# Sixteen residual additions of the second tile moved from VectorE to GpSimd

### What is the reference?

```python
h = rms_norm(x, ln_mix_pre)
proj = h @ w_in
gate_b, gate_c, u, v = split(proj)
y_conv = rms_norm_plain(gate_b * short_conv_causal(gate_c * u, conv_w))     # per head
y_pool = rms_norm_plain(multiscale_pool_causal(v) @ pool_w) * pool_scale    # per group
mix_out = concat(y_conv, y_pool) @ w_out
x = x + rms_norm(mix_out, ln_mix_post)          # the residual chain of this study
hf = rms_norm(x, ln_ffn_pre)
ff = (silu(hf @ w_gate) * (hf @ w_up)) @ w_down
x = x + rms_norm(ff, ln_ffn_post)
```

### Which lines change?

The addition of x to each scaled chunk of the second tile (par 1) is now a `tensor_tensor` of GpSimd, `add_x1`, with a completion count of its own. VectorE keeps the scaling. ScalarE's square, VectorE's later scaling `chain_xf` and SyncE's store wait for GpSimd's count where they waited for VectorE's. On GpSimd's queue the sixteen additions stand in the order of `STD_PLAN`, and the `done` call that issues the two loads into the buffers of f=0 stands behind the additions of m=10.

```diff
@@ in build_program
-        mm, ac, dv = count("mm_done"), count("act_done"), count("vec_done")
+        mm, ac, dv, gp = count("mm_done"), count("act_done"), count("vec_done"), count("pool_done")
...
@@ -457,6 +457,11 @@
             t = Tt[(3, 6)[(i // 2) % 2]][:].bitcast(BF16)
             return t[:, (i % 2) * TT:(i % 2 + 1) * TT]
 
+
+        def x1_wait(q, p, par, i):
+
+            made = dv if par == 0 else gp
+            q.wait_ge(made.sem, made.at("x1", p, par, i))
 
         def tensor_program(q):
             def bank(*key, keep=False):
@@ -1070,7 +1075,7 @@
             def chain_sq(p, par, i):
                 if i >= 4:
                     q.wait_ge(mm.sem, mm.at("cst", p, par, i - 4))
-                q.wait_ge(dv.sem, dv.at("x1", p, par, i))
+                x1_wait(q, p, par, i)
                 act(AF.Square, csq(i), xs(i, par), ("x1_sq", p, par, i))
 
             def chain_rsqrt(p, par):
@@ -1487,6 +1492,8 @@
                 if i + 1 < KC:
                     q.wait_ge(ac.sem, ac.at("e", "out", p, par, i + 1))
                     chain_scale(p, par, i + 1)
+                if par == 1:
+                    return
                 q.wait_ge(x_in[par][i // 2].sem, x_in[par][i // 2].at("x", 2 * p + par, i // 2, "r"))
                 q.wait_ge(dv.sem, dv.at("ms", p, par, i))
                 tt(xs(i, par), mov(i), xs(i, par), ALU.add, ("x1", p, par, i))
@@ -1860,6 +1867,12 @@
                 q.dma_start(out=yT[2 * p + par][:, 2 * n:2 * n + 2, :], in_=ffv2(par, n), accum_op=ALU.add).then_inc(
                     y_out[n].sem, y_out[n].landed(("y", p, par, n)))
 
+            def add_x1(p, i):
+
+                q.wait_ge(x_in[1][i // 2].sem, x_in[1][i // 2].at("x", 2 * p + 1, i // 2, "r"))
+                q.wait_ge(dv.sem, dv.at("ms", p, 1, i))
+                q.tensor_tensor(out=xs(i, 1), in0=mov(i), in1=xs(i, 1), op=ALU.add).then_inc(gp.sem, gp.tick(("x1", p, 1, i)))
+
             gone = set()
             done()
             load_pw(0)
@@ -1877,7 +1890,11 @@
                 for h in range(2):
                     for i in range(8):
                         done(("out", p, h, i))
-                done(std_unit(p, 0, 0, 0), std_unit(p, 0, 0, 1))
+                for m in range(1, 8 * STD_P + 1):
+                    for i in STD_PLAN[m][2]:
+                        add_x1(p, i)
+                    if m == 10:
+                        done(std_unit(p, 0, 0, 0), std_unit(p, 0, 0, 1))
                 for f in STD_F[1]:
                     done(std_unit(p, 1, f, 0), std_unit(p, 1, f, 1))
                 for n in range(NG):
@@ -1907,7 +1924,7 @@
                 q.dma_start(out=xs2(n, where), in_=xt[t][:, 2 * n:2 * n + 2, :]).then_inc(c.sem, c.landed(ev))
 
             def store_x1(p, par, n):
-                q.wait_ge(dv.sem, dv.at("x1", p, par, 2 * n + 1))
+                x1_wait(q, p, par, 2 * n + 1)
                 c = x1_out[par][n]
                 q.dma_start(out=yT[2 * p + par][:, 2 * n:2 * n + 2, :], in_=xs2(n, par)).then_inc(c.sem, c.landed(("x1", p, par, n)))
 
```

More of the change, by code:

```diff
@@ L283, in build_program @@
         consts_in, poolw_in, halo_in = count("consts_in"), count("poolw_in"), count("halo_in")
-        every = [mm, ac, dv, *unit_in, *x_in[0], *x_in[1], *x1_out[0], *x1_out[1], *x1_back, *y_out, *y_end, *chunk_in.values(), *next_in, *rs_io, *conv, *yp_out, *yp_back[0], *yp_back[1],
+        every = [mm, ac, dv, gp, *unit_in, *x_in[0], *x_in[1], *x1_out[0], *x1_out[1], *x1_back, *y_out, *y_end, *chunk_in.values(), *next_in, *rs_io, *conv, *yp_out, *yp_back[0], *yp_back[1],
                  consts_in, poolw_in, halo_in]
```

### What did one profiled run look like?

The page is one execution under the profiler, slowest core; times in us unless marked ns, Lnnn a source line. Parts: engine busy times, 40 slices in busy tenths (PEclk is TensorE's granted clock), DMA queues, the critical chain, the costliest instruction groups (busy, mean ns, idle before and its releaser), DMA issues.

```text
span 2437.0 us, 31361 instructions; the slowest of 8 cores (2427.3 to 2437.0 us)
## 1 busy us (share of the span) xinstructions
PE 2362.5 (97%) x11226; PEld 1068.0 (44%) x11226; DVE 1297.4 (53%) x1945; ACT 655.5 (27%) x1200; POOL 141.7 (6%) x253
## 2 busy tenths in 40 slices
PE   6999999999999999999999999999999999999995
PEld 2444444444444444444444444444444444444442
DVE  5766546556465546333567772654545454543236
ACT  2333444133333221011223334432222222211111
POOL 0000000000000000000010000000000000000001
PEclk9999999999999999999999999999999999999998
DMA  9799668679898554766696636856445454456647
GB/s 212 121 133 127 216 227 169 128 126 146 132 157 131 100 89 98 143 141 224 189 159 118 121 100 233 212 136 108 87 87 89 88 89 88 74 120 138 209 150 138
DMA packets 71401, 338.32 MB, mean 139 GB/s; under 512 B 7888, under 2 KB 10192, under 8 KB 48720
## 3 DMA queue, kind: packets, MB, share of 16 engines
q0 software_dynamic: 36112, 241.71, 55.0%
q1 hardware_dynamic: 35136, 94.60, 12.1%
HBM read 464.73 MB, written 65.54 MB: 218 GB/s over the span
## 4 chain that ended last, share of the span: by engine, by line
PE 87%; DMA 5%; DVE 4%; issue 2%; ACT 1%; DVEq 0%; POOL 0%; SPq 0%; ACTq 0%; POOLq 0%
PE bank L74 87%; DMA unit<-wst_dp 4%; DVE XG L80 1%; DVE unit L80 1%; DVE F L86 1%; DVE F L80 1%; DVE XG L86 1%; DMA unit<-wst_in 0%; DMA F<-xt 0%; DVE tt L80 0%; ACT tt L77 0%; ACT F L77 0%; POOL unit L92 0%; DVEq L71 0%; ACT L77 0%
## 5 line engine op out<-in xcount | busy, mean ns | idle before, releaser
L74 PE MATMUL bank<-XG,unit 128*128 128x512 bf16 x8032 | 1766.2, 380 | 23.0 <-DVE XG L80 8.4
L74 PEld LDWEIGHTS bank<-XG,unit 128*128 128x128 bf16 x8032 | 784.3, 98 | 978.5 <-issue 42.5
L77 ACT ACTIVATE tt<-bank 128x512 f32<-128x512 f32 (+2 forms) x593 | 352.7, 596 | 1109.9 <-PE bank L74 955.0
L74 PE MATMUL bank<-F,unit 128*128 128x512 bf16 x2512 | 557.7, 379 | 3.0 <-DMA unit<-wst_dp 1.7
L74 PEld LDWEIGHTS bank<-F,unit 128*128 128x128 bf16 x2512 | 245.3, 98 | 300.8 <-issue 6.2
L80 DVE TENSOR_TENSOR unit<-unit 128x1024 bf16<-128x1024 bf16 (+1 forms) x480 | 304.5, 670 | 73.6 <-DMA unit<-wst_dp 41.3
L80 DVE TENSOR_TENSOR bank<-bank,tt 128x512 f32<-128x512 f32 x152 | 106.3, 700 | 341.4 <-PE bank L74 341.4
L80 DVE TENSOR_TENSOR tt<-bank,tt 128x512 f32<-128x512 f32 x134 | 92.2, 690 | 185.6 <-PE bank L74 185.6
L80 DVE TENSOR_TENSOR F<-bank,tt 128x512 bf16<-128x512 f32 (+1 forms) x144 | 99.3, 691 | 116.5 <-PE bank L74 97.8
L80 DVE TENSOR_TENSOR tt<-tt 128x512 f32<-128x512 f32 (+1 forms) x150 | 103.4, 690 | 103.9 <-ACT tt L77 94.3
L77 ACT ACTIVATE tt<-F 128x512 bf16<-128x512 f32 (+1 forms) x147 | 90.4, 628 | 248.5 <-DVE F L80 208.7
(11 more groups left out here) (51 smaller groups left out, 527.8 us busy)
## 6 DMA issues: line engine op xcount, KB each, us to landing
unit<-wst_gu POOLq DMA_DIRECT2D x92, 1024.0 KB, 10.2
unit<-wst_in POOLq DMA_DIRECT2D x32, 1024.0 KB, 14.3
unit<-wo_bf POOLq DMA_DIRECT2D x32, 1024.0 KB, 8.4
unit<-wst_dp POOLq DMA_DIRECT2D x32, 896.0 KB, 10.0
unit<-wq_bf POOLq DMA_DIRECT2D x16, 1024.0 KB, 8.4
F<-xt SPq DMA_DIRECT2D x55, 256.0 KB, 6.9
F<-xt SPq DMA_DIRECT2D x27, 512.0 KB, 11.4
XG<-xt SPq DMA_DIRECT2D x21, 512.0 KB, 12.1
```

What stands on the lines that cost most here:

```text
L74: return self.engine.matmul(out, **kw) if self.engine is not None else Nothing()
L77: return self.engine.activation(**kw) if self.engine is not None else Nothing()
```

### How fast was the old version?

| | |
|---|---|
| time, median of 3 runs | 2440.57 us (2439.04 to 2502.69) |
| span of the profiled execution, slowest core | 2437.0 us |
| spans of the 8 cores | 2427.3 to 2437.0 us |
| TensorE (PE) busy | 2362.5 us, 97% |
| VectorE (DVE) busy | 1297.4 us, 53% |
| ScalarE (ACT) busy | 655.5 us, 27% |
| GpSimd (POOL) busy | 141.7 us, 6% |
| granted TensorE clock, mean | 0.991 to 0.994 |

### Faster or slower?

New time over old: 1.0076, so slower.

The changed kernel takes 1.0076 times the time of the kernel before (95% interval 1.0065 to 1.0088). On the median before of 2441.0 us that is 18.6 us more, about 2460 us. Some executions of every kernel take longer, with the cores of one die or of both at a lower granted clock; ratios leave them out, and as the profiled execution of the changed kernel is one of them (cores 0 to 3), its rows are read on core 5, of the other four. With the kernel before, too, core 5 is used where the two are subtracted. Core 5 took 2434.3 us before and 2451.5 after.

What follows compares the result with a forecast made beforehand. TensorE, busy 97% of the span, was taken to set the end, so its stalls add in full. 2440.6 + 11 for late weight loads + 8 for slower GpSimd additions gave about 2460 us, range 2448 to 2476.

Steps and rivals of the forecast that it cites:

- Moving the additions off VectorE buys nothing: Second tile's residual chain, each pass: sixteen additions of 0.69 us leave VectorE, whose additions already keep up with the column sums.
- The floor of the sum: Third f's two weight loads, behind additions 0 to 10: landing 6 to 9 us late, then about 4; about 11 us.
- Slower additions make the loads some 4 us later: GpSimd's queue: at twice VectorE's time, with waits for scalings in places, addition 10 ends some 4 us later.
- Another 8 us from that: Both passes: later addition 10 and column sums stalling TensorE a little before, passed on once per pass; 8 us more.
- The price from a page: GpSimd's two-input addition: the skill's reference puts it at 1.96 times VectorE's; no trace showed it yet.
- The sum of 2452 us by that ratio alone: Whole kernel: with the reference's 1.96 alone, the time would stay near the floor, 2452 us.
- The way to no loss at all: Additions keep VectorE's pace, loads land in 8.5 us in both passes, 1 us late each: 2443 us; no separate chance given.

### Why was the prediction right, and where its steps were off?

The prediction was 2460 us (2448 to 2476), and the measured ratio of 1.0076 (1.0065 to 1.0088) on 2441.0 us gives the same. The main cause of the loss is that two weight loads start late: GpSimd's queue issues them behind eleven additions, and TensorE runs into them. With the additions kept on GpSimd but the two loads issued behind the fifth and the seventh of them, the ratio fell from 1.0076 to 1.0031 and TensorE waited for no such load. With the additions back on VectorE and the two loads held until nearly the same offset, the stretch of the first pass from the start of the second tile's residual chain to the second weight unit of the third group of gate/up products took 44.4 us; it is 43.8 in the changed kernel and 31.3 in the kernel before.

That the sum came out to the microsecond is in part luck. It had 11 us for the wait alone, which measured 12.9, and 8 us for the slower additions on top, which came to 5.7: one term was short by 1.9 and the other long by 2.3.

- **Moving the additions off VectorE buys nothing.** Right: TensorE waited for no addition there before, only 0.8 us for ScalarE and 0.2 for a scaling. It took no work off VectorE either, which the prediction didn't see: VectorE was busy 1297.5 us before and 1301.8 after, on the same core, since its scalings slowed down while GpSimd added: in one pass the sixteen additions of 0.69 us went and the scalings took some 12 us more.
- **The floor of the sum: the loads behind the eleventh addition, even with additions at VectorE's pace, cost 11 us.** Right in mechanism and nearly in size. With the additions on VectorE and just this wait put in, the kernel took 1.0053 times as long, 12.9 us, and TensorE waited 7.7 and 5.0 us in the two passes; 6 to 9 and about 4 were forecast. What the floor left out is that both loads are then issued at once, and the second landed after 18.1 us where the longest before was 16.8. In the second pass of that kernel the granted clock fell behind the wait, and TensorE reached the second unit 0.8 us after its load had landed (1626.51 against 1608.7 + 17.0).
- **Slower additions make the loads some 4 us later.** Right: in the changed kernel the eleventh addition ended 23.7 us after the matmul that starts the chain (418.67 against 394.97), before 20.0 (414.53 against 394.55). The reason was only half seen. The ninth addition, made while VectorE stood idle, took 1.27 us, 1.8 times VectorE's 0.69; the first nine started 1.67 us apart, as they and VectorE's scalings slowed each other down.
- **Another 8 us from that: the later loads, and stalls of the column sums before them.** Too much, and the stalls were no part of it. 18.6 was measured, 12.9 of it with the wait alone, so 5.7 is left. The traces give about as much: the two stretches grew by 22.3 us in place of 15.7, and with the wait alone the granted clock was still low behind the first one, which took 1.7 us more. TensorE did wait for the squares, 2.2 us in each pass, but this added nothing: the wait for the first load follows, 4.8 and 4.4 us, and would have been longer by as much. With the slower additions alone, the loads early, the kernel lost 7.6 us; with the late loads alone it lost 15.9 (its interval is 7 to 25 us) and the two stretches grew by 23.7, where they grew by 22.3 in the changed kernel. So the two losses don't add up: the squares cost time only where the loads are early.
- **The price from a page.** The Trainium skill's GPSIMD Engine Reference, section Performance versus the Vector engine, puts a two-input addition at 1.96 times VectorE's, for 2048 elements. The trace bears this out for 512: 1.8 by the durations (1.27 against 0.69), 2.0 by the distance from one start to the next where VectorE's scaling stood still (1.23 against 0.61). The sum of 2452 us by that ratio alone came out 8 us low: it had neither the slowing of the two engines by each other, which made the loads 3.1 us later than with the wait alone, nor the second load's landing after 17 to 19.5 us.
- **The way to no loss at all.** It needed additions at VectorE's pace and loads that land in 8.5 us. In the changed kernel's two passes the two loads landed after 11.5 and 19.5, and 11.1 and 16.8 us on core 5, and the additions were slower, so it didn't come about.

### What carries over to other kernels?

An engine with 6% of busy time isn't free if its queue also issues the loads: before work is put on it, look where its issues stand, and keep each issue ahead of work that it doesn't depend on. Here that one reordering took the loss from 18.6 to 7.6 us. The rest stays: the slower additions hold up the squares and the column sums on TensorE, and the engine that was relieved wasn't what TensorE waited for. Waits in one stretch don't add up either: what counts is the one that ends last, here the second load's, and a smaller wait or a slow row ahead of it cost nothing. Moving two-input additions from VectorE to GpSimd can leave VectorE just as busy when both work at the same time.

### What did the runs show of the hardware that wasn't expected?

**VectorE and GpSimd slowed each other down.** VectorE's scalings reading two tiles of the on-chip memory, in the window of GpSimd's first nine additions on core 5 (duration in ns, minimum, median, maximum):

```profile
L86 DVE SCALAR_TENSOR_TENSOR F<-F,constsb,tt x9: 745/1751/1758, 396.9 to 408.3; 128x512 f32<-128x512 f32 x9
```

and in the kernel before on the same core, with GpSimd idle:

```profile
L86 DVE SCALAR_TENSOR_TENSOR F<-F,constsb,tt x10: 742/746/752, 398.6 to 412.8; 128x512 f32<-128x512 f32 x10
```

VectorE had no wait between them. The first two scalings, before GpSimd began at 397.8, took 0.75 us; the other seven, once it was adding, took 1.75. GpSimd's additions mostly took 1.71 us then and 1.27 when VectorE was idle. A later scaling took 3.65 us, over the issue of the second load and two whole additions:

```profile
L86 DVE SCALAR_TENSOR_TENSOR F<-F,constsb,tt x1: 3645/3645/3645, 419.1 to 419.1; 128x512 f32<-128x512 f32 x1
...
L80 POOL TENSOR_TENSOR XG<-F,XG x2: 1272/1278/1285, 419.7 to 421.0; 128x512 f32<-128x512 f32 x2
```

A VectorE instruction with only one input there and the other in a matmul bank was not slowed: the gated product at 423.54 took its usual 0.69 us, and the addition on GpSimd that it overlapped took 1.27.

```profile
423.54 0.69 DVE L80 TENSOR_TENSOR F<-bank,tt 128x512 bf16<-128x512 f32 x1 [0.75 <-ACT tt L77]
```

By the Trainium skill's page SBUF — State Buffer, section Who interferes with whom, a VectorE instruction with two inputs there contends with a GpSimd instruction that reads it, and the port pair that they share is locked exclusively. The trace agrees in that both grew, one scaling to one addition. It shows no full exclusion: one scaling and one addition came every 1.68 us, where one behind the other they would take an estimated 1.23 + 0.66 = 1.89 (their distances from start to start when undisturbed). No run here took the slowing away while keeping both engines at work on these inputs, so its cause is argued from these durations.

**The clock fell behind the wait for the loads, and cost time only where no later wait took it up.** After a wait of 4.84 us TensorE came back at a granted clock of 0.50 and stayed there some 4 us, and its rows took 2.2 us more. The stretch did not grow by that, as TensorE then still had to wait for the second load. With the additions on VectorE and the loads held behind addition 10, the first pass had two shorter waits; behind the 3.5 us one the clock was still 1.00, while behind the 4.3 us one it was 0.50 from 435 to 437. There no wait followed, and the 44 matmuls from 433.88 on took 11.33 us, 1.7 more than at the pace of the kernel before (61 in 13.33).

**Two loads issued together didn't land together.** Issued within 0.6 us, the first landed after 11.5 us and the second after 19.5 in the changed kernel's first pass; issued 3.9 us apart before, they took 13.5 and 16.5 on the same core. Counted from the first issue, the second landed after 20.1 us where it was 20.4 before, and in the second pass after 17.3 where it was 19.3: issuing them together brought the pair in at most 2 us sooner.
